# The last of eight routed experts taken out of the loop: the others' result rows gathered during it, its own results added through a weighted one-hot product

## The diff under test

The loop runs over all experts but the last, and the last is written out behind it with the same body. In it no next block is read, transposed or split; the store of the expert before, then the four gathers, are issued early. Rows that belong to the last expert get the index 0 for the gather, a row of zeros. Two 128 x 128 matrices hold, per group, each token's weight at the position of its row among the last expert's rows; they are transposed on TensorE, and the last expert's result, evicted to SBUF by ScalarE, is multiplied by them into PSUM. VectorE adds the gathered part to x first and the product, gated, afterwards. SyncE issues the output stores in place of GpSimd, and two dummy loads go. The diff, cut: what is left out of the loop bodies is the same code at another indentation.

```diff
+        hot = bias[:, 0, 0:256].rearrange("p (s t) -> p s t", s=2)
+        hotT = bias[:, 0, 256:512]
+        hot_2 = bias[:, 1, 0:256].rearrange("p (s t) -> p s t", s=2)
+        got = [(o[:, 0, :], modrow[:, :, :].rearrange("p a c -> p (a c)")), (o[:, 1, :], xr[:, 1, :])]
...
-            for j in range(AHEAD):
-                n = W0 + j
-                sp.wait_ge(split_done, passes * (N_EXP * PER_EXPERT) + (N_SPLIT + j - N_SLOT + 1))
-                sp.dma_start(slot(n, 16), I["moe_w1"][0][0, 0:128, 0:16]).then_inc(slot_full[n % N_SLOT], 16)
-
+            for s, name in ((0, "y_prompt"), (1, "y_sample")):
+                sp.wait_ge(Q["x_done"], 7 + s)
+                sp.dma_start(O[name][0], x[:, s, :]).then_inc(y_out, 16)
...
-            passes = pool.value_load(n_pass[0:1, 0:1], min_val=1, max_val=2)
-            with pool.Fori(0, passes * N_EXP) as it:
+            last = pool.value_load(n_pass[0:1, 1:2], min_val=N_EXP - 1, max_val=2 * N_EXP - 1)
+            with pool.Fori(0, last) as it:
                 pool.wait_ge(Q["gather_mm"], it * 2 + 2)
                 pool.dma_start(xr[:, 0, :], XY[bass.ds(it + 1, 1), :, :].rearrange("b p c -> p (b c)")).then_inc(xe_in, 16)
                 pool.wait_ge(Q["y_a"], it + 1)
                 pool.wait_ge(Q["y_d"], it + 1)
                 pool.dma_start(XY[bass.ds(it, 1), :, :].rearrange("b p c -> p (b c)"), y_e).then_inc(y_put, 16)
+            pool.wait_ge(Q["y_a"], last + 1)
+            pool.wait_ge(Q["y_d"], last + 1)
+            pool.dma_start(XY[bass.ds(last, 1), :, :].rearrange("b p c -> p (b c)"), y_e).then_inc(y_put, 16)
             pool.wait_ge(Q["y_all"], 1)
+            pool.wait_ge(Q["rows_y"], 1)
             for s in range(2):
-                for j, dst in enumerate((o, xr)):
-                    pool.indirect_dma_start(dst[:, s, :], None, XY.rearrange("b p c -> (b p) c"),
+                for j in range(2):
+                    pool.indirect_dma_start(got[s][j], None, XY.rearrange("b p c -> (b p) c"),
                                             bass.IndirectOffsetOnAxis(row_y[:, s, j:j + 1].bitcast(u32), 0)).then_inc(y_got[s], 16)
-            for s, name in ((0, "y_prompt"), (1, "y_sample")):
-                pool.wait_ge(Q["x_done"], 7 + s)
-                pool.dma_start(O[name][0], x[:, s, :]).then_inc(y_out, 16)
...
-                passes = pe.value_load(n_pass[0:1, 0:1], min_val=1, max_val=2)
-                with pe.Fori(0, passes) as p:
-                    with pe.Fori(0, N_EXP) as e:
-                        it = p * N_EXP + e
...
+                last = pe.value_load(n_pass[0:1, 1:2], min_val=N_EXP - 1, max_val=2 * N_EXP - 1)
+                def expert(it, final):
...
+                                               hi[:, c, cols], lo[:, c, cols], f == 0 and i == 0 and c == 0,
+                                               f == N_FE - 1 and i == PIECES[f] - 1 and c == 1)
+                                if final and n == 0 and f == N_FE - 1 and i == PIECES[f] - 1:
+                                    last.then_inc(Q["y_half"], 1)
+                            last.then_inc(slot_used, 1)
...
+                    turn(N_FE - 1)
+                    down(N_FE - 2, [PIECES[N_FE - 2] - 1])
+                    if final:
+                        wait("hot_ready", 1)
+                        for s in range(2):
+                            last = T(bank(2, 128, a=128 * s), hot[:, s, :])
+                        last.then_inc(Q["hot_T"], 1)
+                    else:
                         pe.wait_ge(xe_in, it * 16 + 16)
                         take()
-                        down(N_FE - 1, range(PIECES[N_FE - 1]))
+                    down(N_FE - 1, range(PIECES[N_FE - 1]))
+
+                with pe.Fori(0, last) as it:
+                    expert(it, False)
+                expert(last, True)
+                wait("hotT_ready", 1)
+                for s in range(2):
+                    for n in range(2):
+                        if s == 0:
+                            wait("y_last", n + 1)
+                        last = mm(bank(2 * s + n), hotT[:, 128 * s:128 * s + 128], y_e[:, 512 * n:512 * n + 512], start=True, stop=True)
+                    last.then_inc(Q["back_mm"], 1)
...
+                        if final and j == AHEAD + 8:
+                            act.wait_ge(y_put, last * 16 + 32)
+                            A(n_done, ident[:, 0:1], ACT.Copy).then_inc(Q["y_all"], 1)
...
+                    if not final:
                         expert_hi(it + 1, 0)
                         expert_x(it + 1)
                         expert_hi(it + 1, 1)
-                act.wait_ge(slot_used, passes * (N_EXP * PER_EXPERT) + W0)
-                act.wait_ge(y_put, passes * (16 * N_EXP) + 16)
-                A(y_e[:, 0:512], bank(4), ACT.Copy).then_inc(Q["y_a"], 1)
-                act.wait_ge(xe_in, passes * (16 * N_EXP))
-                act.wait_ge(y_put, passes * (16 * N_EXP) + 32)
-                A(n_done, ident[:, 0:1], ACT.Copy).then_inc(Q["y_all"], 1)
+
+                with act.Fori(0, last) as it:
+                    expert(it, False)
+                expert(last, True)
+                wait("hot_T", 1)
+                A(hotT, bank(2, 256), ACT.Copy).then_inc(Q["hotT_ready"], 1)
+                wait("y_half", 1)
+                A(y_e[:, 0:512], bank(4), ACT.Copy).then_inc(Q["y_last"], 1)
+                act.wait_ge(slot_used, last * PER_EXPERT + (W0 + PER_EXPERT))
+                A(y_e[:, 512:1024], bank(5), ACT.Copy).then_inc(Q["y_last"], 1)
...
-                v.tensor_copy(row_x[:, :, :], rj)
-                TS(row_y[:, :, :], rj, float(TOK), None, ALU.add).then_inc(Q["rows_ready"], 1)
+                v.tensor_copy(row_x[:, :, :], rj).then_inc(Q["rows_ready"], 1)
...
+                def last_rows():
+
+                    link(TS(c_(0, "ssq"), c_(0, "cnt"), float(N_EXP * TOK), -float(TOK), ALU.mult, ALU.add))
+                    link(TS(pj, rj, c_(0, "ssq"), None, ALU.subtract))
+                    link(TS(gap, pj, -0.5, None, ALU.is_lt))
+                    link(STT(rj, rj, float(TOK), gap, ALU.add, ALU.mult))
+                    v.tensor_copy(row_y[:, :, :], rj).then_inc(Q["rows_y"], 1)
+
+                def last_hot(s):
+
+                    TS(hot[:, s, :], K("iota"), pj[:, s, 0:1], c_(s, "w1"), ALU.is_equal, ALU.mult)
+                    link(TS(hot_2[:, s, :], K("iota"), pj[:, s, 1:2], c_(s, "w2"), ALU.is_equal, ALU.mult))
+                    ins = TT(hot[:, s, :], hot[:, s, :], hot_2[:, s, :], ALU.add)
+                    if s:
+                        ins.then_inc(Q["hot_ready"], 1)
+
+                def expert(it, final):
...
+                        if final and j == AHEAD:
+                            last_rows()
+                        if final and j in (AHEAD + 4, AHEAD + 6):
+                            last_hot((j - AHEAD - 4) // 2)
...
+                    if not final:
                         expert_lo(it + 1, 0)
                         expert_x(it + 1)
                         expert_lo(it + 1, 1)
-                dve.wait_ge(slot_used, passes * (N_EXP * PER_EXPERT) + W0)
-                dve.wait_ge(y_put, passes * (16 * N_EXP) + 16)
-                v.tensor_copy(y_e[:, 512:1024], bank(5)).then_inc(Q["y_d"], 1)
+
+                with dve.Fori(0, last) as it:
+                    expert(it, False)
+                expert(last, True)
                 dve.wait_ge(gate_in, 32 * gates_by(5))
                 for s in range(2):
+                    ys, zs = got[s]
                     dve.wait_ge(y_got[s], 32)
-                    ys = o[:, s, :]
                     link(TS(ys, ys, c_(s, "w1"), None, ALU.mult))
-                    link(STT(ys, xr[:, s, :], c_(s, "w2"), ys, ALU.mult, ALU.add))
+                    link(STT(ys, zs, c_(s, "w2"), ys, ALU.mult, ALU.add))
                     link(TT(ys, ys, gate[:, s, 1, :], ALU.mult))
+                    link(TT(x[:, s, :], x[:, s, :], ys, ALU.add))
+                for s in range(2):
+                    ys = got[s][0]
+                    wait("back_mm", s + 1)
+                    link(TT(ys, banks(2 * s, 1024), gate[:, s, 1, :], ALU.mult))
                     TT(x[:, s, :], x[:, s, :], ys, ALU.add).then_inc(Q["x_done"], 1)
```

More of the change, by code:

```diff
@@ L140, in build_program @@
         c_lat = sb("c_lat", [128, 640])
-        n_pass = sb("n_pass", [128, 1], i32)
+        n_pass = sb("n_pass", [128, 2], i32)
         MOD = nc.dram_tensor("gate_rows", (DEPTH, 2, 2, 2 * D), f32).ap()
@@ L403, in build_program @@
                  "P_ready", "rows_ready", "gather_mm", "xe_hi", "xe_ready", "e_silu", "e_hid", "e_T", "e_hT_hi", "e_hT",
-                 "y_a", "y_d", "y_all", "zeroed"]
+                 "y_a", "y_d", "y_all", "zeroed", "rows_y", "hot_ready", "hot_T", "hotT_ready", "y_half",
+                 "y_last", "back_mm"]
         Q = {n: sem(n) for n in names}
@@ L535, in _ @@
```

(192 more changed lines are left out.)

## What the kernel has to compute

```python
def moe_ffn(x, router, w1, w3, w2):
    logits = (x @ router).astype(jnp.float32)
    top_v, top_i = lax.top_k(logits, TOP_K)          # TOP_K = 2
    wts = jax.nn.softmax(top_v, axis=-1)
    gates = jnp.sum(jax.nn.one_hot(top_i, N_EXPERTS, dtype=jnp.float32) * wts[..., None], axis=-2)
    out = jnp.zeros(x.shape, jnp.float32)
    for e in range(N_EXPERTS):                       # 8
        out = out + gates[..., e:e + 1] * swiglu(x, w1[e], w3[e], w2[e])
    return out.astype(x.dtype)
...
x = x + gate * moe_ffn(norm(x), ...)                 # 1024 -> 3584 -> 1024 per expert
```

## Where the time went without the edit

| | us |
|---|---|
| measured time, median of 3 (lowest to highest) | 1674.56 (1674.28 to 1678.89) |
| the profiled execution's own time, and its span | 1673.66, 1672.1 |
| TensorE busy over the span | 1532.2 (92%) |
| VectorE, ScalarE busy | 1171.7 (70%), 921.4 (55%) |
| a weight piece of the experts, issue to landing (median, 336 loads) | 6.9 |
| TensorE's last product, start and end | 1639.83, 1640.22 |
| the last eight transposes of a next block, in the chain that ended last | 0.87 |
| output store of 512 KB, issue to landing | 2.9 |

### Profiler output for the unedited kernel

How to read it: one execution, slowest core, us unless ns; L and a number is a source line. 1 busy time by engine, 2 the same in 40 slices (tenths; PEclk the granted TensorE clock), 3 DMA queues, 4 the chain that set the end, 5 groups by cost and what they waited for, 6 DMA issues and landing times.

```text
span 1672.1 us, 19579 instructions
## 1 busy us (share of the span) xinstructions
PE 1532.2 (92%) x6992; PEld 1172.2 (70%) x6992; DVE 1171.7 (70%) x1201; ACT 921.4 (55%) x793; POOL 62.6 (4%) x109
## 2 busy tenths in 40 slices
PE   3998888999799777999999999999999999999992
PEld 1564457888555444888888888888888888888881
DVE  2254554444535455698888888888888888888884
ACT  1212134343221213577877877877777778777771
POOL 6000000000000000100000000000000000000001
PEclk8988898999899889799999999999999999999996
DMA  9959877865285955599999999999999999999972
GB/s 311 360 140 418 317 258 245 285 211 164 81 250 173 400 198 185 205 392 369 387 380 375 377 380 376 394 361 384 376 381 368 395 379 363 390 373 379 388 284 88
DMA packets 189930, 524.22 MB, mean 314 GB/s; under 512 B 10816, under 2 KB 71376, under 8 KB 183744
## 3 DMA queue, kind: packets, MB, share of 16 engines
q1 hardware_dynamic: 164240, 492.36, 79.9%
q0 software_dynamic: 7344, 20.72, 3.7%
q10 hardware_dynamic: 18304, 10.60, 2.0%
HBM read 506.03 MB, written 17.60 MB: 313 GB/s over the span
## 4 chain that ended last, share of the span: by engine, by line
PE 80%; DVE 7%; ACT 5%; DMA 4%; issue 3%; ACTq 0%; POOL 0%; DVEq 0%; POOLq 0%
PE PS L569 21%; PE PS L571 20%; PE PS L570 20%; PE PS L643 6%; PE PS L575 5%; PE PS L858 2%; DMA ring<-in_w_in 2%; DVE parts L1892 2%; PE PS L589 1%; DMA ring<-in_ada_w 1%; ACT arena L1164 1%; ACT parts L1321 1%; PE PS L673 1%; PE PS L657 1%; DMA o<-in_norm_g 1%
## 5 line engine op out<-in xcount | busy, mean ns | idle before, releaser
L1892 DVE TENSOR_TENSOR parts<-ring,parts 128x2048 fp32r<-128x2048 f32 x338 | 770.6, 2290 | 112.9 <-ACT parts L1321 111.6
L1321 ACT ACTIVATE parts<-ring 128x2048 fp32r<-128x2048 f32 x338 | 647.7, 1919 | 215.9 <-PE PS L571 215.8
L569 PE MATMUL PS<-parts 128*128 128x512 f32 x1608 | 634.7, 395 | 11.7 <-DVE parts L1892 4.1
L570 PE MATMUL PS<-parts 128*128 128x512 f32 x1608 | 628.3, 391 | 0.0
L571 PE MATMUL PS<-parts 128*128 128x512 f32 x1608 | 628.3, 391 | 0.0
L569 PEld LDWEIGHTS PS<-parts 128*128 128x128 f32 x1608 | 303.0, 188 | 78.8 <-DVE parts L1892 7.9
L571 PEld LDWEIGHTS PS<-parts 128*128 128x128 f32 x1608 | 302.8, 188 | 64.5
L570 PEld LDWEIGHTS PS<-parts 128*128 128x128 f32 x1608 | 303.2, 189 | 61.8 <-issue 0.2
L643 PE MATMUL PS<-ring,xnT 128*128 128x420 f32 (+1 forms) x320 | 125.9, 548 | 4.1 <-ACT xnT L1139 3.8
L1472 DVE TENSOR_TENSOR parts<-ring,parts 128x2048 fp32r<-128x2048 f32 x33 | 75.5, 2288 | 51.6 <-PE PS L571 50.2
L643 PEld LDWEIGHTS PS<-ring,xnT 128*128 128x128 f32 x320 | 63.0, 203 | 56.5 <-issue 48.9
(11 more groups left out here) (288 smaller groups left out, 894.0 us busy)
## 6 DMA issues: line engine op xcount, KB each, us to landing
ring<-in_moe_w SPq DMA_DIRECT2D x336, 1024.0 KB, 6.9
ring<-in_ada_w SPq DMA_DIRECT2D x48, 1024.0 KB, 12.0
ring<-in_w_in SPq DMA_DIRECT2D x32, 840.0 KB, 6.0
ring<-in_ffn_w SPq DMA_DIRECT2D x44, 512.0 KB, 5.0
ring<-in_w_out SPq DMA_DIRECT2D x16, 1024.0 KB, 7.0
ring<-in_ffn_w SPq DMA_DIRECT2D x11, 1024.0 KB, 4.9
expert_rows<-zeros ACTq DMA_DIRECT2D x17, 512.0 KB, 4.2
ring<-in_w_in SPq DMA_DIRECT2D x8, 832.0 KB, 4.7
```

Source lines behind the costliest of these rows:

```text
L569: mm(out, s_hi, m_hi, start=start, stop=False)
L570: mm(out, s_hi, m_lo, start=False, stop=False)
L1321: A(w_hi(j), slot(n), ACT.Copy).then_inc(hi_ready, 1)
L1892: TT(w_lo(j, 3), slot(W0 + j), w_hi(j).bitcast(f32), ALU.subtract).then_inc(split_done, 1)
```

## Measured

The changed kernel takes 1653.72 us, median of 4 runs (1649.38 to 1658.56), beside 1674.42 us for the kernel before (4 runs, 1670.16 to 1678.89). The profiled execution took 1651.98 us, its span is 1650.3 us.

A forecast was written before the change was run, and what follows sets the result against it. TensorE was taken to set the last expert's pace, with a serial tail of 32 us behind it. The tail was to lose 12.2 us, with 0.3 us charged for small VectorE operations: 1662.5 us, range 1659.5 to 1667.

The forecast's parts named there:

- The direction: Whole kernel: faster, chance 0.93; within 0.3% had 0.05 and slower 0.02.
- the largest term: Tail after the last expert: with gathers early, VectorE's passes end at 1650.1 instead of 1662.34, 12.2 us less.
- behind them the last output store and closing, 9.8 us, which stay: Program's end, behind VectorE's last pass: the last output store and closing keep their 9.8 us.
- The forecast for DMA traffic and for TensorE: Last expert: gathers add 2.1 MB, about 5.8 us of traffic, taken up by 9 us of weight-load slack; TensorE sets the pace.
- The eleven small VectorE operations: Last expert: these added operations were charged 0.3 us.
- the eight transposes: Last expert: the next block's eight transposes (0.87 us) give way to two, mostly hidden, as VectorE ends last.

## Review

### Why the forecast missed its range

**The direction and the largest term were right.** The forecast was 1662.5 us (1659.5 to 1667), and the kernel took 1653.72. The forecast took 12.2 us off VectorE's end: with the gathers already there, the eight passes over the gathered rows begin when VectorE's last weight piece is done, and only four passes follow on the one-hot product. From the end of that weight piece to VectorE's end it is 26.35 us in the kernel before (1635.99 to 1662.34) and 14.05 us in the changed one (1633.16 to 1647.21): 12.3 us less. Counted from TensorE's last weight product, VectorE ends 10.45 us later, where the kernel before takes 22.1 us: 11.7 us less.

**What makes these 11.7 us is the early gather.** With everything of the change kept, and the gathers alone put behind the last expert, the tail is back at 22.1 us, and the kernel takes 1666.65 us beside 1671.46 for the kernel before. The one-hot product by itself earns nothing there. It spares the last expert's rows their store and their share of the gather (gathers start 1.0 us behind TensorE's last weight product instead of 6.35 us), and then pays with four more VectorE passes of 1.23 us. Its worth is that the gathers no longer depend on the last expert. Even of those 5.35 us a part is not its own. In the kernel before, VectorE was still splitting a dummy piece, loaded for an expert that never comes, when TensorE's last product ended at 1640.22, and evicted its half of the result only behind that:

```profile
1639.58 2.29 DVE L1892 TENSOR_TENSOR parts<-ring,parts 128x2048 fp32r<-128x2048 f32 x1
1641.79 0.68 DVE L1964 COPY xnT<-PS 128x512 f32<-128x512 f32 x1
```

ScalarE evicted the other half from 1640.34 on. So leaving out the dummy pieces alone should save about 1.4 us there; that is an estimate from these rows, and no run tried it.

**The step that failed: "behind them the last output store and closing, 9.8 us, which stay".** This stretch fell to 3.1 us, and these 6.7 us are most of the miss: the medians differ by 20.7 us, the forecast had 11.9. The step took the time from VectorE's last operation to the end for store and fixed closing. What filled its last 6.3 us was GpSimd's drain, the instruction with which that engine leaves the program: it takes 9.2 us from its last store, and SyncE, with the outputs landed, waited the last 6.3 us for it. The change moved the output stores to SyncE, so GpSimd's last instruction now ends more than 90 us ahead of VectorE's, and its drain is over in the shadow of the last expert. Three kernels show it. With the stores alone moved to SyncE in the kernel before, the ratio was 0.9953 (0.9930 to 0.9975), and 3.0 us lay behind VectorE's end. With the stores alone put back on GpSimd in the changed kernel, 9.6 us lay there. With the stores on SyncE and GpSimd merely made to wait for the last output, moving nothing, it was 8.8 us: the late end of GpSimd's program costs the time, not its late DMA. The diff showed the stores changing queues, and the prediction left that line out of its sum. It could be read from the trace of the kernel before: behind the last output store more than 6 us pass in which no DMA engine moves anything and no engine computes, so something other than the store holds the end.

The Trainium skill, in "VectorE: DVE Perf Modes", section "The DRAIN you can't avoid", tells a second kind of DRAIN from VectorE's pipeline flush, one of the preamble and postamble that the runtime puts around a kernel, constant at about 12 ns on all five engines. The drains at the start of this program come near that, 7 to 10 ns on four engines and 184 ns on GpSimd. Those at its end are no constant: SyncE's takes 7 ns, GpSimd's 8.3 to 22.6 us. Whether the page means these, no run shows; for this program the measurement decides.

**The forecast for DMA traffic and for TensorE held.** The gathers and the weights did slow each other down. A gather landed 9.4 to 9.7 us after its issue, beside 4.8 to 5.3 us in the kernel before, and a weight piece 9.4 us (median of the last 40) beside 7.3 us for those of the same expert in the kernel before, and 6.5 us with the gathers put behind it. The weight pieces are loaded several ahead through the ring, and that lead took it up, and TensorE waited for nothing in the last expert. The eleven small VectorE operations, charged at 0.3 us, cost nothing either.

**A smaller miss.** From the store of the rows in front of it to TensorE's last weight product, the last expert became 1.4 us shorter. About 0.6 us of that are the eight transposes (0.87 us) that made way for two. They end TensorE's work sooner, but not VectorE's, and so were hidden, as the forecast said: they are also the difference between the 12.3 and the 11.7 us above. The other 0.8 us count, for VectorE was through with its last weight piece 0.8 us sooner after that store. The traces put them down to a table load of ScalarE, which the forecast did not have. In the kernel before:

```profile
1536.73 1.28 ACT L1353 ACT_TABLE_LOAD   x1
1538.02 1.03 ACT L1353 ACTIVATE xnT<-PS 128x1024 f32<-128x1024 f32 x1
1543.32 0.50 PE L569 MATMUL PS<-parts 128*128 128x512 f32 x1 [0.41 <-DVE parts L1892]
```

ScalarE loads a table of functions for 1.28 us before it applies SiLU, the next weight pieces are split later, and TensorE waits for one. Before the transposes that follow, TensorE is 0.77 us later after the store than in the changed kernel. Written out behind the loop, the last expert has no such load:

```profile
1532.71 1.92 ACT L1339 ACTIVATE parts<-ring 128x2048 fp32r<-128x2048 f32 x1 [0.80 <-PE PS L572]
1534.53 1.01 ACT L1369 ACTIVATE xnT<-PS 128x1024 f32<-128x1024 f32 x1
```

The load and the wait stand in the last expert of both kernels that run it in the loop, and in none of the four that write it out; no run changed the load alone. The experts still in the loop of the changed kernel keep both.

**What the spans cannot say.** Of the 21.8 us between the two spans, 2.1 us lie ahead of the last expert, and those I put down to the executions, not to the change; 1.8 of them are there before the first expert. The matmuls that gather the first expert's rows, in code that the change leaves alone, began anywhere from 671.32 to 683.94 us in the six kernels profiled, at 680.10 in the kernel before, at 678.33 in the changed one, and at 671.32 in the one that differs from the kernel before only in who issues the output stores. Single runs of the kernel before spread from 1661.42 to 1681.02 us. So 11.7 + 6.7 + 1.4 = 19.8 us are the change's by the traces, and 20.7 us is the difference of the medians; the interval of the ratio (15 to 26 us) holds both.

### What to carry to other kernels

An end that waits for gathered data can be shortened by splitting the data, not the wait: what is known early is gathered and worked into the sum while the last producer still runs, and only the last producer's part comes by a short path. The short path alone gained nothing here; the independence it gave to the other part was worth 11.7 us in the tail. Look also at which engine leaves its program last: if GpSimd does, its drain of 8 to 9 us lies open, and issuing the last stores from another queue removed 6.7 us with a three-line edit.

### What the runs showed of the hardware

- GpSimd's closing drain ends long after the last thing that GpSimd did, and what it moved last changes that little. It ended 8.7 and 8.5 us behind the record of a last plain store (9.2 and 9.1 us from its issue), 9.0 to 9.1 us behind the last of four late gathers (14.0 us long, as it began with the first), and 8.3 us behind mere waiting. In the changed kernel, beside the weight stream, it ended 11.3 us behind the fourth gather's record. The closing drains of TensorE, VectorE and ScalarE ended within 0.2 us of the engine's last operation (VectorE's 1.26 us began with an operation of 1.23 us), and SyncE's took 0.007 us. What GpSimd's waits for inside stays open.
- A table load of ScalarE took 1.28 us, and the TensorE wait that followed it was 0.4 us.
- GpSimd's record of one indirect gather was 0.93 to 0.99 us long with no weights on the DMA engines, and 1.86 to 3.02 us beside the weight stream.
- A 512 KB output store took 0.34 to 0.37 us to issue and 2.6 us to land from SyncE, and 0.56 to 0.58 and 2.9 us from GpSimd. The Trainium skill, "DMA: Bandwidth & Descriptors", section "SWDGE vs HWDGE vs iDMA", has GpSimd's descriptors computed in software and SyncE's by hardware with a faster setup; the trace agrees that SyncE's store was the faster one.
